# Loading the tiles of x for the first norm from two DMA queues instead of one

**Profile.** The page is one execution under the profiler, slowest core; times in us unless marked ns, Lnnn a source line. Parts: engine busy times, 40 slices in busy tenths (PEclk is TensorE's granted clock), DMA queues, the critical chain, the costliest instruction groups (busy, mean ns, idle before and its releaser), DMA issues. The chain is left out here.

```text
span 3989.2 us, 39396 instructions; the slowest of 8 cores (3951.0 to 3989.2 us)
## 1 busy us (share of the span) xinstructions
PE 2684.5 (67%) x11206; PEld 974.2 (24%) x11206; DVE 1848.5 (46%) x2110; ACT 1858.0 (47%) x2340; POOL 15.1 (0%) x34
## 2 busy tenths in 40 slices
PE   1203233326967777777777777775988988988989
PEld 0101011105411111111111111112443433433433
DVE  2402555563157677666766676762222222222221
ACT  2301754762147877777777777771111111111111
POOL 0100000000000000000000000000000000000000
PEclk9998566667979888888888888887998988988978
DMA  7794000000000000000000000005342342342332
GB/s 129 140 110 56 0 6 6 0 0 15 18 26 1 1 1 1 1 1 1 1 1 1 1 1 1 1 1 158 110 113 85 92 136 78 103 123 83 106 100 70
DMA packets 222647, 186.72 MB, mean 47 GB/s; under 512 B 22100, under 2 KB 204500, under 8 KB 221432
## 3 DMA queue, kind: packets, MB, share of 16 engines
q1 hardware_dynamic: 220856, 159.03, 13.9%
q0 software_dynamic: 1584, 25.17, 5.7%
HBM read 192.55 MB, written 41.44 MB: 59 GB/s over the span
## 5 line engine op out<-in xcount | busy, mean ns | idle before, releaser
L545 PE MATMUL ps_o<-sb_PT,sb_Vt 128*128 128x512 bf16 x2048 | 697.4, 426 | 331.9 <-ACT sb_PT L582 147.3
L586 ACT ACTIVATE sb_PT<-ps_s,sb_strip 128x1024 bf16<-128x1024 f32 x840 | 870.0, 1151 | 39.7 <-PE ps_s L534 19.5
L534 PE MATMUL ps_s<-sb_qT,sb_kT 64*128 64x512 bf16 x2048 | 437.5, 424 | 81.2 <-ACT sb_rz L597 39.2
L646 DVE TENSOR_TENSOR sb_accb<-sb_accb,sb_PT 128x1024 bf16<-128x1024 bf16 x512 | 353.0, 689 | 66.9 <-ACT sb_PT L586 36.5
L832 DVE TENSOR_TENSOR sb_actT<-ps_pu,sb_sg 128x512 bf16<-128x512 f32 x176 | 121.8, 692 | 533.9 <-PE ps_pu L754 533.9
L792 ACT ACTIVATE sb_sg<-ps_pg 128x512 f32<-128x512 f32 x176 | 105.1, 597 | 492.5 <-PE ps_pg L746 492.4
L766 PE MATMUL ps_po<-sb_wd,sb_actT 128*128 128x512 bf16 x1408 | 317.1, 389 | 0.0
L655 DVE TENSOR_TENSOR sb_acc<-sb_acc,sb_accb 128x1024 f32<-128x1024 f32 x224 | 274.6, 1226 | 39.8 <-DVE sb_accb L646 39.8
L582 ACT ACTIVATE sb_PT<-ps_s 128x1024 bf16<-128x1024 f32 x184 | 188.4, 1024 | 203.7 <-DVE ps_s L630 200.7
L545 PEld LDWEIGHTS ps_o<-sb_PT,sb_Vt 128*128 128x128 bf16 x2048 | 128.4, 99 | 626.5 <-issue 626.5
L777 ACT ACTIVATE sb_junk<-sb_hblk 128x1024 bf16<-128x1024 f32 x64 | 67.6, 1057 | 434.4 <-DVE sb_hblk L804 434.4
(11 more groups left out here) (111 smaller groups left out, 2578.4 us busy)
## 6 DMA issues: line engine op xcount, KB each, us to landing
sb_wg<-w_gate_b SPq DMA_DIRECT2D x88, 512.0 KB, 4.3
sb_wu<-w_up_b SPq DMA_DIRECT2D x88, 512.0 KB, 5.9
sb_xt<-x SPq DMA_DIRECT2D x32, 512.0 KB, 3.6
sb_hblk<-x SPq DMA_DIRECT2D x32, 512.0 KB, 6.0
out<-sb_ot SPq DMA_DIRECT2D x32, 512.0 KB, 2.7
w_gate_b<-w_gate POOLq DMA_DIRECT2D x4, 1408.0 KB, 53.1
w_up_b<-w_up POOLq DMA_DIRECT2D x4, 1408.0 KB, 103.9
w_down_b<-w_down POOLq DMA_DIRECT2D x11, 512.0 KB, 149.0
```

The lines of the kernel that those rows point to most:

```text
L534: m = pe.matmul(k.ps_s[g % NSL][:, w, :], lhsT=k.kT[rows, h, kt * P:(kt + 1) * P], rhs=k.qT[rows, h, qb * TB:(qb + 1) * TB], start=True, s ...
L545: m = pe.matmul(k.ps_o[:, w, :], lhsT=k.Vt[:, kt, h * P:(h + 1) * P], rhs=k.PT[g % NPT][:, w, :], start=(kt == 0), stop=(kt == NT - 1))
L586: act.activation(out=k.PT[g % NPT][:], in_=k.ps_s[g % NSL][:], func=AF.Exp, bias=k.strip32[:, h, cc:cc + 1]).then_inc(k.s_p, 1)
L646: dve.tensor_tensor(out=k.accb[:], in0=k.accb[:], in1=k.PT[g % NPT][:], op=ALU.add).then_inc(k.s_acc, 1)
```

**Starting point.**

- time, median of 3 runs: 3963.79 us (3962.2 to 4183.12)
- the profiled execution's own time: 3990.22 us
- its span, slowest core (all cores): 3989.2 us (3951.0 to 3989.2)
- TensorE busy, of the span: 67%
- VectorE / ScalarE busy: 46% / 47%
- queue of the hardware-made transfers: share of 16 DMA engines: 13.9%
- queue of GpSimd's transfers: share of 16 DMA engines: 5.7%
- loads of x for the first norm: 32 of 512 KB, median 3.6 us from issue to landing

**Computes.**

```python
def rms_norm(x, g):
    y = xf * lax.rsqrt(jnp.mean(xf * xf, axis=-1, keepdims=True) + NORM_EPS)
    return (y * g).astype(x.dtype)

n = rms_norm(h, attn_norm_g[l])                  # the stage of the change
q, k, v, xr, gr = split(einsum('bsd,de->bse', n, w_in[l]))
y_attn = diff_attention(q, k, v, lam, rel_bias, subln_g[l], lambda_init)
y_lru = bidirectional_rglru_group(xr, gr, ...)
h = h + einsum('bse,ed->bsd', concatenate([y_attn, y_lru]), w_out[l])
n2 = rms_norm(h, ffn_norm_g[l])
h = h + einsum('bsf,fd->bsd', silu(n2 @ w_gate) * (n2 @ w_up), w_down[l])
return rms_norm(h, final_norm_g)
```

**Patch.** The loads of even tiles stay with SyncE; those of odd tiles are issued by ScalarE, in the loop in which it makes the statistics. ScalarE issues tile 1 ahead of its loop, and tile i + 2 at the head of each odd turn i, after waiting until VectorE has scaled tile i - 1.

```diff
+def load_x(k, eng, i):
+    if i >= XR:
+        eng.wait_ge(k.s_nb, i - XR + 1)
+    eng.dma_start(out=k.xt[i % XR][:], in_=k.x_d[i * P:(i + 1) * P, :]).then_inc(k.d_xt[i % XR], 16)
+
+
 def sp_norm(k, sp):
-    for i in range(NT):
-        if i >= XR:
-            sp.wait_ge(k.s_nb, i - XR + 1)
-        sp.dma_start(out=k.xt[i % XR][:], in_=k.x_d[i * P:(i + 1) * P, :]).then_inc(k.d_xt[i % XR], 16)
+    for i in range(0, NT, 2):
+        load_x(k, sp, i)
 
 
 def act_norm(k, act):
     own = Chain(k.s_rstd)
+    load_x(k, act, 1)
     for i in range(NT):
+        if i % 2 and i + 2 < NT:
+            load_x(k, act, i + 2)
         act.wait_ge(k.d_xt[i % XR], 16 * (i // XR + 1))
```

**Predicted.** The prediction took VectorE's closed loop, not the loads of x, to bound the first norm. With -1 to 0 us at the start and 0 to +0.2 us in each of 16 turns, it gave 3965 us, between 3952 and 3982.

**After the run.** Change in run time: +4.8%.

The changed kernel took 4158.48 us (median of 4 executions, 4113.4 to 4201.67) against 3965.24 us for the kernel before (4 executions, 3962.2 to 4183.12). The ratio is 1.0478, with a 95% interval from 1.0447 to 1.0508: measured as slower by 4.8%. The ratio leaves out executions in which one die lags the other at a lower clock, so it isn't the quotient of the two medians.

What follows compares the result with a forecast made beforehand.

Steps and rivals of the forecast that it cites:

- the sum: Whole kernel: -1 to 0 us at the start, 0 to +0.2 us in each of 16 turns, so 0 to +3 us.
- the runs themselves differ by more: Whole kernel: executions vary by more than the predicted 0 to +3 us; the range given was 3952 to 3982 us.
- the loads don't bound the norm: First norm: a tile takes 3.25 us in a closed loop; ScalarE's 1.58 us wait for DMA costs nothing.
- closed loop of scaling, transposes and copy: First norm, VectorE: scaling 0.74 us, transposes, copy 1.23 us, next scaling; 3.25 us a tile.
- ScalarE's issue would be just hidden: Odd turns of the norm: issue of at most 0.43 us, factor ready at 160.25, wanted at 160.59, margin 0.34 us.
- The rival: Odd turns: issue costs 1.5 us on ScalarE, overrun about 0.8 us each, 13 us in all, about 3978 us; no separate chance.
- the start would gain up to a microsecond: First tiles of the norm: a second queue takes away perhaps a microsecond, -1 to 0 us.

**Why the prediction was wrong.**

It gave 3965 us, a range of 3952 to 3982, and a chance of 0.03 for slower by over 2%; measured were 4158.48 us, a ratio of 1.0478.

**The main cause of the measured outcome is TensorE's granted clock, and the change doesn't lower it.** In dense stretches the clock falls from 1.00 to 0.81 of 2.4 GHz, on two, four or more cores, for anything from some tens of microseconds to the whole rest of the kernel. On core 6 of the changed kernel's profile the stages behind 2700 us took 194 us longer by it than in the profile of before. All 5 first executions of the changed kernel had cores with a mean clock of 0.84 or less. Of the 5 first ones of the kernel before, the one of 4183.12 us belongs with them by its time (its clocks aren't on record), and the profiled one, of 3990.22 us, has the lowered clock in short stretches. Over 61 later executions of the unchanged kernel 32 had a core with a mean clock of 0.849 or less, and over 12 later ones of the changed kernel 6 had. In the others the changed kernel takes 3964.1 us and the unchanged one 3962.3 us. So the 4.8% compare executions at a lowered clock with executions at nearly full clock. That all five first executions fell on one side is what a chance of about one half gives once in 32 times. In all, and by these means, 11 of 17 executions of the changed kernel and 33 of 66 of the unchanged one, that of 4183.12 us included, had the lowered clock; a small difference between these shares isn't excluded, and why just those first five had it wasn't found out.

**The step that failed** is the last of the sum, "the runs themselves differ by more", with a range of 30 us behind it. It put the clock at nothing; measured, the lowered clock took an execution to between 4000.8 and 4208.4 us, up to about 245 us above the others. The three times of before already spanned 3962.2 to 4183.12 us, one of them 220 us up, and the range and the chances left it out. The profile of before, too, was of 3990.22 us with cores 38 us apart, and in it cores 2 and 3 stand at 0.81 near the end (384 matmuls in 100 us on core 3, against 466 on core 5). In the profile of the changed kernel the same stands on the first view: cores of one program, 3998.9 to 4155.1 us, with mean clocks of 0.792 to 0.833.

**That the loads don't bound the norm: right, and shown.** With 29 of the 32 loads left out, the norm still took 103.2 us and the kernel 3962.0 us, at a mean clock of 0.853 or more on all cores. With VectorE's order alone changed (the next tile scaled before the copy of this one), the norm fell to 77 to 80 us and the kernel to 3942.5 us at such clocks. So the closed loop of scaling, transposes and copy was the bound, and ScalarE's 1.5 us of waiting for DMA in each turn was slack, as its running one tile ahead had told. By the Trainium skill, page "DMA: Bandwidth & Descriptors", section "Issuing engines are not separate DMA queues", transfers issued by several engines run interleaved on the same 16 DMA engines, and only the time of issuing is saved. The trace agrees as far as it goes: a load landed 3.5 us after its issue from either engine in the profile of the changed kernel, 3.6 us in that of before.

**That ScalarE's issue would be just hidden: right in kind, the margin was smaller.** The prediction left 0.34 us in an odd turn less "some" for semaphores; the trace shows 0.20 us (factor ready at 160.27, scaling at 160.47). The issue took 0.34 us, within the bound of 0.43. From the first scaling to the last copy the norm grew by 0.6 us in all. The rival, an issue of 1.5 us on ScalarE, didn't come about.

**That the start would gain up to a microsecond: wrong in sign.** From the first issue of a load to the first squares it takes 4.3 to 4.5 us with one queue and 5.4 to 5.7 us with two (means of the eight cores), about 1.2 us longer, where the sum had -1 to 0. Together with the 0.6 us this makes about 1.8 us, inside the 0 to 3 us of the sum, and it is the larger part. The times of the whole kernel fit (3964.1 against 3962.3 us), but they can't show it: 12 new executions of the unchanged kernel gave 3964.4 us by themselves. The loads of the first two tiles now start at the same moment, which is the likely reason and wasn't tried apart.

**What lowers the clock.** In the unchanged kernel with zeros as an operand of nearly all its matmuls, and all instructions and waits kept, 0 of 12 executions had a core with a mean clock under 0.85, beside 13 of 26 with real data on the same chip. So it answers to the data, which points to a limit on what the chip draws; whether it is the data in the matmul array or elsewhere wasn't separated. The Trainium skill states such a rule (page "TensorE: Matmul & The Clock Gate", Part 1, the part on the peak-current limiter): the whole die goes to 13/16 of the clock, 1.95 GHz, once a third core of it runs dense matmuls, and not with all-zero operands. The level agrees (0.81 in the rows), and so do the zeros. That it sets in with the third dense core does not: in the profile of the unchanged kernel all eight cores were busy with matmuls for 24.89 us or more of the 25 us from 2825 us on, and again of those from 3725 us on, each time at a clock of 1.00. Nor did it take a whole die: in the changed kernel's profile, in the 25 us from 3300 us on, counted from each core's start, core 1 did 97 matmuls at 0.81 and core 2 of the same die 117 at 1.00.

What tips one execution over and spares the next wasn't tried and stays open; how the cores' dense stretches lie in time is one candidate.

**What to carry to other kernels.**

- Before a difference of times is explained, look at the clock and span of every core. Cores of one program that lie over 100 us apart, and a loss that sits in stages the change doesn't touch, point away from the change. If the unchanged kernel has a second cluster of times, a handful of executions can fall into it by chance; repeat both kernels side by side and compare at equal clock. A mean over the whole span can hide a short lowered stretch; look at dense stretches near the end too.
- An engine's wait for DMA is worth something only if its result is wanted at once. Ask which tile the waiting engine is at: here it was a tile ahead, so taking the loads away altogether gave nothing, and swapping two steps in VectorE's order gave 20 us.
- Giving an in-order compute engine a transfer to issue makes it wait for that transfer's buffer. The 0.34 us of the issue are the smaller part; what goes is the lead it had. With VectorE's order swapped and two queues, ScalarE waited 21.6 us for VectorE over the norm, and the norm was 3 to 5 us longer than with one queue.

**What the runs showed of the hardware.**

- TensorE's granted clock has a level of 0.81 of 2.4 GHz in stretches where the engine is busy without a gap. In the changed kernel's profile cores 2 and 3 had it from the projections into the attention (about 950 to 1700 us) and were back at 1.00 in the FFN, while cores 0, 1, 6 and 7 had it to the end.
- Cores 0 and 1, 2 and 3, 4 and 5, 6 and 7 go together. Of the 32 executions of the unchanged kernel with a core at 0.849 or less in the mean, 24 had all four cores of one die under 0.853, 5 all eight, 1 six and 2 only two neighbours. But the pairs of a die need not have it at the same time: cores 2 and 3 had it early in the changed kernel's profile, cores 0 and 1 late.
- In the attention, where other engines set the pace, core 6 ran at 0.80 instead of 0.86 and finished as many matmuls (4214 against 4211). In the FFN, which TensorE bounds, the clock cost 194 us on that core. The same lowered clock was free in one stage and dear in another.
